# The scan's gate z in token form: silu from PSUM, turned by TensorE one turn later

**Trace summary.** How to read it: one execution, slowest core, us unless ns; L and a number is a source line. 1 busy time by engine, 2 the same in 40 slices (tenths; PEclk the granted TensorE clock), 3 DMA queues, 4 the chain that set the end, 5 groups by cost and what they waited for, 6 DMA issues and landing times.

```text
span 2058.9 us, 32405 instructions
## 1 busy us (share of the span) xinstructions
PE 2016.0 (98%) x12848; PEld 1775.0 (86%) x12848; DVE 1374.1 (67%) x1898; ACT 1044.3 (51%) x1481; POOL 68.8 (3%) x99
## 2 busy tenths in 40 slices
PE   6999999999999999999999999999899999999998
PEld 4668988788899889999999898898799889997886
DVE  4448654567766666777777777777875756775555
ACT  4225555544443354444566666666554445774432
POOL 0001200000000001000001000000000000000000
PEclk9999999999999999999999999999999999999999
DMA  8785532357765544555555555556354454233552
GB/s 352 306 335 184 187 121 102 123 211 272 274 265 182 211 180 175 186 210 202 192 202 223 208 194 208 200 202 227 114 206 164 173 195 162 105 123 143 205 185 101
DMA packets 59966, 401.99 MB, mean 195 GB/s; under 512 B 6892, under 2 KB 9356, under 8 KB 12876
## 3 DMA queue, kind: packets, MB, share of 16 engines
q1 hardware_dynamic: 54240, 376.07, 49.5%
q0 software_dynamic: 4608, 22.87, 2.9%
q10 hardware_dynamic: 1008, 1.53, 0.2%
HBM read 394.08 MB, written 6.36 MB: 194 GB/s over the span
## 4 chain that ended last, share of the span: by engine, by line
PE 94%; DVE 3%; DMA 1%; ACT 1%; issue 1%; DVEq 0%; SPq 0%; ACTq 0%
PE ps L2272 12%; PE ps L2274 12%; PE ps L2273 12%; PE ps L2260 11%; PE ps L2262 10%; PE ps L2261 10%; PE ps L2280 10%; PE ps L2281 5%; PE ps L2365 1%; PE ps L2753 1%; PE ps L2513 1%; PE ps L2491 1%; DMA raw<-in_tiles 1%; PE ps L2916 1%; PE ps L2350 1%; PE ps L2502 1%
## 5 line engine op out<-in xcount | busy, mean ns | idle before, releaser
L1135 DVE TENSOR_TENSOR w_lo<-raw,w_hi 128x1024 fp32r<-128x1024 f32 (+1 forms) x612 | 744.3, 1227 | 434.6 <-ACT w_hi L496 432.8
L496 ACT ACTIVATE w_hi<-raw 128x1024 fp32r<-128x1024 f32 (+1 forms) x612 | 638.0, 1052 | 591.3 <-PE ps L2274 228.3
L2272 PE MATMUL ps<-act,w_hi 128*128 128x256 f32 x1616 | 464.7, 288 | 0.0
L2274 PE MATMUL ps<-act,w_lo 128*128 128x256 f32 x1616 | 457.1, 283 | 0.0
L2273 PE MATMUL ps<-act,w_hi 128*128 128x256 f32 x1616 | 457.1, 283 | 0.0
L2280 PE MATMUL ps<-act,w_hi 128*128 128x512 f32 x896 | 315.2, 397 | 1.3 <-DVE side L1419 1.3
L2272 PEld LDWEIGHTS ps<-act,w_hi 128*128 128x128 f32 x1616 | 309.9, 192 | 3.9 <-issue 3.4
L2273 PEld LDWEIGHTS ps<-act,w_hi 128*128 128x128 f32 x1616 | 310.0, 192 | 2.6 <-issue 2.2
L2274 PEld LDWEIGHTS ps<-act,w_lo 128*128 128x128 f32 x1616 | 309.9, 192 | 0.0
L2281 PE MATMUL ps<-act,w_lo 128*128 128x256 f32 x896 | 250.2, 279 | 0.0
L2260 PE MATMUL ps<-w_hi,gated 128*128 128x512 f32 x576 | 227.7, 395 | 2.3 <-DVE gated L2013 1.4
(11 more groups left out here) (339 smaller groups left out, 2649.5 us busy)
## 6 DMA issues: line engine op xcount, KB each, us to landing
raw<-in_tiles SPq DMA_DIRECT2D x350, 1024.0 KB, 4.8
gatedf<-acs_dram POOLq DMA_DIRECT2D x8, 1024.0 KB, 6.3
xf_dram<-gatedf POOLq DMA_DIRECT2D x8, 512.0 KB, 3.3
tables<-xf_dram POOLq DMA_DIRECT2D x8, 512.0 KB, 3.7
raw<-in_tiles SPq DMA_DIRECT2D x4, 672.0 KB, 4.6
x<-in_x SPq DMA_DIRECT2D x2, 1024.0 KB, 6.7
side<-in_ctx SPq DMA_DIRECT2D x2, 1024.0 KB, 11.1
side<-in_ln_g POOLq DMA_DIRECT2D x2, 1024.0 KB, 6.9
```

The lines of the kernel that those rows point to most:

```text
L496: e.activation(w_hi[:, nth(u) % SPLIT, :, :w], raw[:, t % RAW, 2 * h:2 * h + 2, :w], ACT.Copy).then_inc(hi_done, 1)
L1135: e.tensor_tensor(w_lo[:, slot, :, :w], raw[:, t % RAW, 2 * h:2 * h + 2, :w], w_hi[:, slot, :, :w].bitcast(F32), ALU.subtract).then_inc(lo ...
L2272: e.matmul(o, wh, hi, start=first and f % 2 == 0, stop=False, skip_group_check=True)
L2274: ins = e.matmul(o, wl, hi, start=False, stop=last and f % 2 == 1, skip_group_check=True)
```

**Starting point.**

| what | value |
|---|---|
| median of three runs | 2057.05 us |
| the profiled execution's own time | 2060.47 us |
| its span | 2058.9 us |
| TensorE busy | 2016.0 us (98%) |
| VectorE busy | 1374.1 us (67%) |
| ScalarE busy | 1044.3 us (51%) |
| granted TensorE clock, mean | 0.993 |
| one turn (1153.90 to 1202.70), TensorE busy | 48.80 of 48.80 us |
| the same turn, VectorE and ScalarE busy | 36.37 and 32.26 us |
| share of TensorE in the chain that ended last | 94% |

**Reference program.**

```python
def ssd_mixer(x, w_in, ...):
    proj = x @ w_in                                  # 256 x 2048 by 2048 x 10304
    z, xbc, dt = jnp.split(proj, [SSD_D_INNER, SSD_D_INNER + SSD_CONV_DIM], -1)
    ...
    y = ssd_chunked(xs, dt, a, bm, cm, chunk)
    y = y + d_skip.reshape(g, r)[..., None] * xs
    yg = (y * jax.nn.silu(z.astype(jnp.float32))).reshape(b, L, g, SSD_NORM_GROUP)
    yg = yg * lax.rsqrt(jnp.mean(yg * yg, -1, keepdims=True) + RMS_EPS)
    return (yg.reshape(b, L, SSD_D_INNER) * norm_g) @ w_out
```

**Change tried.** z is computed with tokens on the partitions: the activations are stationary, 512 weight columns move. The row factor is then one value per partition, and ScalarE takes the silu straight from the two PSUM banks with that factor as its scale, into SBUF. In the next turn TensorE turns the result by eight transposes into two PSUM banks, and VectorE multiplies y by it from there. `z_scale` is gone. In ScalarE's order the silu moves from behind split 12 to ahead of the decay and of split 12. The last group is turned inside turn 7, after its output tile 1. Waits change with it, as the diff shows.

```diff
+        zt_bank = lambda g: 4 if last_group(g) else 2
-            def z_silu(g):
-                e.wait_ge(S["z_read"], g + 1)
-                fixed()
-                e.activation(z_gate, z_gate, ACT.Silu).then_inc(S["z_silu"], 1)
+            def z_silu(g, used):
+                b = z_bank(g)
+                e.wait_ge(units_used, used)
+                if not (isinstance(g, int) and g == 0):
+                    e.wait_ge(S["z_turned"], g)
+                e.wait_ge(S["xf_stored"], 16 * G)
+                for n in range(2):
+                    ins = e.activation(z_gate[:, n * 512:(n + 1) * 512], ps[:, b + n, :], ACT.Silu, scale=sm[:, 92 + n:93 + n])
+                ins.then_inc(S["z_silu"], 1)
...
             def scan_turn(g, i):                     # ScalarE
                 ahead(11)
+                z_silu(g, nth(ZO) + 8 + 16 * i)
                 decay(g, 0)
                 decay(g, 1)
                 ahead(12)
-                z_silu(g)
                 ahead(13)
...
             def y_gate(g):                           # VectorE
-                e.wait_ge(S["z_silu"], g + 1)
+                e.wait_ge(S["z_turned"], g + 1)
                 for n in range(2):
                     e.wait_ge(S["y_step"], 10 * g + 2 * n + 2)
                     v = tx[:, n * 512:(n + 1) * 512]
-                    e.tensor_tensor(v, v, z_gate[:, n * 512:(n + 1) * 512], ALU.mult).then_inc(S["y_step"], 1)
+                    e.tensor_tensor(v, ps[:, zt_bank(g) + n, :], v, ALU.mult).then_inc(S["y_step"], 1)
...
             def scan_turn(g, i):                     # VectorE
                 ahead(10, 2)
-                z_scale(g, nth(ZO) + 8 + 16 * i)
                 y_mean(g - 1)
...
+            def turn_z(g):                           # TensorE
+                e.wait_ge(S["z_silu"], g + 1)
+                if last_group(g):
+                    e.wait_ge(dve_freed, out_freed(24))
+                b = zt_bank(g)
+                for c in range(4):
+                    for tt in range(2):
+                        ins = e.transpose(ps[:, b + c // 2, (c % 2) * 256 + tt * P:(c % 2) * 256 + (tt + 1) * P],
+                                          z_gate[:, tt * 512 + c * P:tt * 512 + (c + 1) * P], ident)
+                ins.then_inc(S["z_turned"], 1)
...
             def out_tile(t, g, u0, i, step, high=0, low=YL):
                 elif t == 3:
                     e.wait_ge(dve_freed, out_freed(4 * g))
+                    if isinstance(g, int) and g == 6:
+                        e.wait_ge(S["y_step"], 76)
+                elif t == 1:
+                    e.wait_ge(S["z_silu"], g + 2)
                 else:
-                    e.wait_ge(S["z_read"], g + 2)
+                    e.wait_ge(S["y_step"], 10 * g + 6)
...
             def scan_turn(g, i):                     # TensorE
-                gemm(ZO, 2, act, 0, False, i, 16, ends=False)
+                gemm(ZO, 2, act, 0, True, i, 16, ends=False)
+                turn_z(g - 1)
                 y_product(g - 1)
-                gemm(ZO + 2, 2, act, 0, False, i, 16, kc0=4, starts=False, ends=False)
+                gemm(ZO + 2, 2, act, 0, True, i, 16, kc0=4, starts=False, ends=False)
...
-                gemm(ZO + 4, 4, act, 0, False, i, 16, kc0=8, starts=False)
+                gemm(ZO + 4, 4, act, 0, True, i, 16, kc0=8, starts=False)
                 y_norm(g - 1)
                 for t in range(4):
                     out_tile(t, g - 1, ZO + 8, i, 16)
                     if last and t == 1:
+                        turn_z(7)
                         y_product(7)
```

More of the change, by code:

```diff
@@ L368, in build @@
         z_gate = gatedf[:, ZS:ZS + 1024]
-        chunks = lambda v: v.rearrange("p (c t) -> p c t", c=4)
         z_bank = lambda g: 4 if isinstance(g, int) and g == 0 else 0
+        zt_bank = lambda g: 4 if last_group(g) else 2
         cb_bank = lambda g: 0 if isinstance(g, int) and g == 0 else 4
@@ L409, in build @@
             diff_ready decay_ready m_ready y_mm y_step y_act y_stat
-            z_silu z_read xf_stored xf_loaded y_hi y_lo ln_rows
+            z_silu z_turned xf_stored xf_loaded y_hi y_lo ln_rows
             ln_stats ln_act ln_rstd ln_dve ln_piece half_made x3_hi x3_lo lat_sq lat_mean lat_root lat_rstd
@@ L897, in _ @@
             splits(Z0 + 6, 6)
-            z_silu(0)
+            z_silu(0, nth(Z0) + 8)
             def scan_turn(g, i):
@@ L1653, in weighted @@
                                 ALU.mult).then_inc(S["xdt_step"], 1)
[L1655 to L1661, removed]
             def y_skip(g):
@@ L1725, in _ @@
             splits(Z0 + 8, 4)
-            z_scale(0, nth(Z0) + 8)
             e.wait_ge(S["x_scaled"], 1)
@@ L2742, in y_product @@
                 e.wait_ge(S["xdt_step"], g + 1)
-                e.wait_ge(S["z_read"], 1)
                 if not (isinstance(g, int) and g == 0):
@@ L2789, in _ @@
             e.wait_ge(S["dt_ready"], 1)
-            gemm(Z0, 6, act, 4, False, ends=False)
+            gemm(Z0, 6, act, 4, True, ends=False)
             e.wait_ge(dve_freed, OUT_FREED)
             group_products(0)
-            gemm(Z0 + 6, 2, act, 4, False, kc0=12, starts=False)
+            gemm(Z0 + 6, 2, act, 4, True, kc0=12, starts=False)
             def scan_turn(g, i):
```

**Estimate beforehand.** TensorE was taken to bound the scan. 10 us less for z's passes, 8 more for transposes and 5 more for the turn 7 stall made it 3 us slower: 2060.0 us, range 2055.0 to 2064.5.

**Outcome.** Change in run time: +0.8%.

The change made the kernel slower: 2076.85 us, the median of four runs (2073.42 to 2077.20), beside a median of 2057.41 us before. The two medians are 19.4 us apart; the ratio on record is 1.008, with a 95% interval of 1.0068 to 1.0092. The profiled execution of the changed kernel has a span of 2075.3 us, 16.4 us over the 2058.9 us of before. The profile before was taken in an execution of 2060.47 us, 3 us over the median, so the two profiles account for 16.4 of the 19.4 us; the rest is of the size of the spread of the kernel before (2057.04 us at a mean granted clock of 0.996 to 2062.28 us at 0.993 in the 24 runs beside the experiments).

What follows compares the result with a forecast made beforehand.

Steps and rivals of the forecast that it cites:

- In turns 1 to 6 I count a few tenths of slack left: Scan turns 1 to 6: splits 12, 13 and masks come about 2.4 us later, yet a few tenths of slack remain.
- the strongest way to a slower end: Turns 1 to 6: no slack there, late splits stop TensorE by 0.7 us in each; the kernel then takes 2064 us.
- The stall in turn 7: Last group's transposes wait for VectorE's addition of output tile 0: one stall of about 5 us, not given back later.
- Stream alone: 2 us faster: TensorE's own work without waits: z's passes save about 10 us in all, eight transposes a group add about 8 us.
- that TensorE bounded the scan before the change: Scan before the change: TensorE busy for all 48.8 us of a turn and 94% of the chain of waits.
- the scaling taken from VectorE: Scaling of z that VectorE loses: about 1.2 us a turn, off the path, so no gain counted.

**Why the prediction was wrong.**

I forecast 2060.0 us (2055.0 to 2064.5), no clear difference; it became 2076.85 us. The main cause: TensorE, which had no recorded wait in the scan before, waits after the change for VectorE's late additions of output tiles, five times for about 1.45 us at the start of a turn and once for 5.07 us in turn 7, and behind that long wait its granted clock is at about half, which costs another 2.8 us. With the wait at the start of a turn relaxed, so that z waits only for the tile whose bank it writes, the five turns took 244.43 us instead of 253.11, so these waits cost 8.7 us with all that hangs on them (7.2 us are listed as idle). Together that is 16.6 of the 17.8 us by which the scan became longer; the other 1.2 us lie in small pieces of the turns that no run separates.

**Where the step failed: "In turns 1 to 6 I count a few tenths of slack left", which put the waits of these turns at nothing.** They cost 8.7 us. I had followed the later silu only into the splits that TensorE needs next. VectorE's order goes on from there to the additions of the output tiles, and the next turn's z may not start before tile 2 is added. Before, that addition ended 0.43 us before z's first pass:

```profile
1195.09 1.41 DVE L1714 SCALAR_TENSOR_TENSOR x<-ps,sm,x 128x512 f32<-128x512 f32 x2
...
1196.93 0.28 PE L2272 MATMUL ps<-act,w_hi 128*128 128x256 f32 x1
```

(1195.09 + 1.41 = 1196.50.) Counted from the start of the turn's y product, the addition ended after 42.57 us before (1153.93 to 1196.50) and after 43.93 us in the changed kernel, 1.36 us later. TensorE in turn was ready for z after 42.46 us (1204.20 to 1246.66: its last pass before z starts at 1246.43, and the next could follow 0.23 us later) instead of 43.00 (1153.93 to 1196.93), 0.54 us sooner, because z's passes had become shorter. 1.36 + 0.54 - 0.43 = 1.47 us is what the addition came too late by. I had reckoned with an earlier TensorE in turn 7 alone.

With the silu put back behind split 12 (and two banks exchanged for it) the addition ended 42.46 us after the y product, as early as before, and the turn took 49.15 us instead of 50.6: it is the silu's place that makes the addition late. With the silu left in its new place but z waiting only for tile 1, whose bank it writes, the turn took 48.9 us: it is this one wait that turns the lateness into time. Most of the 0.25 us between these two is the rest of the same wait: with the silu put back, z still starts 0.13 us behind the addition's end, since TensorE comes sooner than before. I named waits of 0.7 us a turn, on late splits, as the strongest way to a slower end (2064 us); the waits were of 1.45 us, 1.7 us with the restart, and stood in another place.

On the table load the Trainium skill, "ScalarE: Activation LUTs", section "What ACT_TABLE_LOAD costs", gives about 2.66 us for every switch to another set, a drain of 1.38 us included. The trace does not show that drain: the split before ends at 1225.92, the load runs from 1225.94 for 1.28 us, and the silu starts at 1227.23.

**The stall in turn 7: right in cause and size, but not in what follows it.** I put it at about 5 us, from the transposes of the last group that wait for output tile 0's addition; it measured 5.07 us. With the last group alone made as before, turn 7 took 51.41 us beside 51.42 before the change and 59.95 after it. What I left out is the clock. The eight transposes took 1.87 us (1443.57 to 1445.44) where they take 0.96 us elsewhere, and the y product 4.65 us where it took 2.75: 2.8 us more. The windows of the changed kernel around it, with the granted clock as the third number from the end:

```profile
1425.00:1436.00 11.00, 10.85 (x50) 8.75 (x49) 4.24 (x6) 10.94 (x14) 1.45 (x3) 1.00 0.91 356
1443.57:1450.09 6.52, 6.52 (x41) 4.73 (x41) 0.98 (x1) 0.00 (x0) 0.00 (x0) 0.56 0.37 148
1450.09:1456.00 5.91, 5.91 (x28) 4.79 (x27) 5.79 (x10) 2.05 (x4) 0.00 (x0) 1.00 0.29 96
```

**"Stream alone: 2 us faster": right for the passes, but nothing of it reached the end.** I took 1.3 us off a block of z for its 96 long passes instead of 192 short ones, and 1.05 us on for eight transposes. Read from the starts in one turn of the kernel with the relaxed wait, z's passes take 22.04 us beside 23.30 before, 1.26 us less (an estimate that leaves out the delay behind the last pass), and the transposes 0.97 us. That would make a turn 0.3 us shorter; it took 48.9 us beside 48.85. The 0.3 us stand behind z's last pass, where TensorE makes the sums of the norm from row sums of VectorE. The row sums, the last pass of z and the first sums, before and in the kernel with the relaxed wait:

```profile
1173.42 0.69 DVE L1695 TENSOR_REDUCE tables<-ps 128x128 f32<-128x512 f32 x1
...
1174.58 0.28 PE L2274 MATMUL ps<-act,w_lo 128*128 128x256 f32 x1
1174.70 0.28 PE L2763 MATMUL ps<-tables,t 128*128 128x2 f32 x2
...
1222.61 0.68 DVE L1692 TENSOR_REDUCE tables<-ps 128x128 f32<-128x512 f32 x1
...
1222.93 0.39 PE L2257 MATMUL ps<-w_hi,act 128*128 128x512 f32 x1
1223.34 0.38 PE L2769 MATMUL ps<-tables,t 128*128 128x2 f32 x2
```

Before, the row sums ended 0.59 us ahead (1174.11 to 1174.70) and the first sums started 0.12 us after z's last pass. With the shorter z the sums start 0.05 us after the row sums end (1223.29 to 1223.34), 0.41 us after a pass that takes 0.23, and the first of them then take 0.25 us instead of 0.14. The distance of 0.05 to 0.06 us is the same in all seven turns of the changed kernel and of the one with the relaxed wait, so this too is a wait for VectorE, too short to stand in a list of waits (a long pass is recorded with 0.39 us, which covers nearly all of the 0.41). No run removed it, so its price of 0.3 us a turn is read from the starts only.

**Right:** that TensorE bounded the scan before the change. I had also put the scaling taken from VectorE at nothing: VectorE's busy time in a turn fell from 36.36 to 34.87 us while the turn grew, but no run tests the scaling by itself, and behind the change VectorE is what TensorE waits for.

**What to carry to other kernels.**

An engine with a third of its time idle can still hold the next wait by a few tenths: when an operation moves forward in an engine's fixed order, follow every later item of that order to its own waiter, the freeing of buffers as well as the supply of data, and read the slack of each from the trace (here 0.43 us before the move). A waiter that starts at the same short distance behind its releaser in every turn (0.13 us and 0.05 us here) is waiting, though the list of waits names no time for it. A wait that covers more than the buffer it protects costs nothing until its last part is late; split by bank, this one gave back nearly the whole loss of the turns. And a gain in passes of the busiest engine is worth only as much as the other engines have slack for: of 1.26 us gained on z the transposes took 0.97, and the 0.3 us left over went into a wait for VectorE.

**What the runs showed of the hardware.**

While TensorE stood for 5.07 us (to 1443.57) its granted clock fell to 0.50, the lower of its two levels (1.2 of 2.4 GHz), and stayed there for the first 5.73 us of work behind the wait; then it was 1.00 again:

```profile
1442.60:1443.57 0.97, 0.00 (x0) 0.03 (x1) 0.97 (x3) 0.00 (x0) 0.00 (x0) 0.50 0.63 101
1443.57:1449.30 5.73, 5.73 (x32) 4.26 (x34) 0.98 (x1) 0.00 (x0) 0.00 (x0) 0.50 0.42 169
```

In the kernel with the relaxed wait the same happened behind a wait of 5.06 us (0.62 over the window from 1437 to 1443). Behind the 2.48 us wait of the kernel with the silu put back it did not; the transposes and the y product there, between 1434 and 1438, ran at 1.00:

```profile
1434.00:1438.00 4.00, 3.99 (x41) 3.08 (x42) 1.12 (x2) 0.00 (x0) 0.00 (x0) 1.00 0.61 238
```

So one long wait cost half as much again as it lasted (2.8 us on 5.07), and with the wait shortened to 2.48 us the clock's part was gone. The Trainium skill, "TensorE: Matmul & The Clock Gate", section "What's actually happening", says that the clock is held at 1.2 GHz unless activity releases it, and the rows agree: 0.50 behind the long wait and 1.00 in steady work. One of the four runs of the changed kernel took 2073.42 us at a mean clock of 0.994, the others about 2077 us at 0.991; that it missed the slow stretch would fit the difference, but so would missing another one, since the kernel before, which has no long wait in the scan, also varies between 0.993 and 0.996; no trace here decides it.
